# The gates' modulation rows summed by VectorE instead of TensorE in a hybrid mixer block

### Which function is being tuned?

```python
mx = (silu(c) @ w_mod + b_mod)[:, None, :]        # 1024 -> 6 * 1024
sh1, sc1, g1, sh2, sc2, g2 = split(mx, 6)
hx = modulate(rmsnorm(x, g_norm1), sh1, sc1)      # sh1, sc1: wanted first
px = hx @ w_in        # columns: A 3*512, q, k, v 512 each, Hyena 3*512, conformer 2*512, gates 4*1024
...                   # attention over a window and the context, two convolutions, a long convolution
merged = sum(sigmoid(gate_b) * (z_b @ w_b) for b in (A, attention, Hyena, conformer))
x = x + g1 * (merged @ w_o)                       # g1, g2: a row, the same for every token
x = x + g2 * swiglu(modulate(rmsnorm(x, g_norm2), sh2, sc2))   # sh2, sc2: columns
```

### What was edited?

The chunks "row" become chunks "late" 8 to 15, which VectorE sums into eight tiles `macc` (before: one), and TensorE keeps only the sum over the partitions (`gate_row_sum`). VectorE's chunks now stand one behind each of the pieces 1 to 6 of u and two behind the last (before: four in u), four behind the keys' norm (as before, then of other columns), and one in each of the last four heads. The loads are placed anew, four of them behind gate chunks; ScalarE's copies of the strips go, a load of the residual's tile moves from before the own chunks into head 5, and a few tiles have new places.

```diff
 CHUNKS = [("mod", j) for j in range(6)] + [("u", 0), ("mod", 6), ("mod", 7)]
-CHUNKS += [("u", 1), ("late", 0), ("u", 2), ("u", 3), ("late", 1)]
-CHUNKS += [("late", 2), ("kv", 0), ("kv", 1), ("late", 3), ("kv", 2), ("kv", 3)]
-CHUNKS += [("late", j) for j in range(4, 8)] + [("q", j) for j in range(2)] + [("own", j) for j in range(3 * NB)]
+CHUNKS += [("u", 1), ("late", 0), ("late", 1), ("u", 2), ("late", 2), ("u", 3)]
+CHUNKS += [("late", 3), ("late", 4), ("late", 5), ("kv", 0), ("late", 6), ("late", 7), ("kv", 1), ("kv", 2)]
+CHUNKS += [("late", 8), ("kv", 3)] + [("late", j) for j in range(9, 12)]
+CHUNKS += [("q", j) for j in range(2)] + [("own", j) for j in range(3 * NB)]
 for _h in range(HEADS):
     CHUNKS += [("gate", 2 * _h), ("gate", 2 * _h + 1)]
-    if _h == 1:
-        CHUNKS += [("row", 0), ("row", 1)]
-    if _h >= 2:
-        CHUNKS += [("row", _h)]
+    CHUNKS += [("late", j) for j in {4: (12,), 6: (13,), 7: (14, 15)}.get(_h, ())]
     if _h == 3:
...
 SLOTS = 3
-JOINS = {("own", 2): 10, ("own", 3): 8, ("own", 8): 9, ("row", 0): 3, ("row", 1): 4, ("gate", 4): 12,
-         ("gate", 5): 13, ("gate", 10): 5, ("branch", 0): 11,
+JOINS = {("own", 2): 10, ("own", 3): 8, ("own", 8): 9, ("gate", 3): 3, ("gate", 4): 4, ("gate", 5): 12,
+         ("gate", 6): 13, ("gate", 10): 5, ("branch", 0): 11,
          ("branch", 6): 6, ("branch", 7): 7, ("wo", 0): 8, ("fi", 3): 9, ("fo", 0): 10}
-LEAVES = {("gate", 1): 8, ("gate", 2): 9, ("gate", 6): 10, ("gate", 8): 12, ("row", 4): 13, ("branch", 1): 11}
+LEAVES = {("gate", 1): 8, ("gate", 2): 9, ("gate", 6): 10, ("gate", 8): 12, ("gate", 10): 13, ("branch", 1): 11}
...
         tap_t = at("tap_t", 189, [P, 2, DB])
-        macc = at("macc", 193, [P, DB])
+        macc = [at(f"macc{g}", kb, [P, DB]) for g, kb in enumerate((193, 193, 193, 195, 193, 112, 114, 156))]
         dl = at("dl", 197, [P, DB])
...
         qsq = at("qsq", 22, [P, DB])
-        qT = at("qT", 156, [P, NB, P])
+        qT = at("qT", 197, [P, NB, P])
         ksq = at("ksq", 158, [P, DB])
...
         z_hi = {b: at(f"z_hi{b}", kb, [P, NB, P], F32R) for b, kb in ((Z_A, 62), (Z_CF, 66), (Z_NA, 36), (Z_HY, 64))}
-        lrow2 = [at(f"lrow2_{i}", kb, [P, DB]) for i, kb in enumerate((197, 158))]
...
         a_pt = at("a_pt", 188.5, [P, KEYS])
-        lnt = at("lnt", 112, [P, 4, P])
-        lnq = at("lnq", 114, [P, NB, P])
+        lnt = at("lnt", 158, [P, 4, P])
+        lnq = at("lnq", 195, [P, NB, P])
...
         s_lsum = sem("s_lsum")
-        s_rcp = sem("s_rcp")
         s_rsum = sem("s_rsum")
...
         s_csg = sem("s_csg")
-        s_csl = sem("s_csl")
         s_cs = sem("s_cs")
...
                     sp.wait_ge(s_qtr, 1)
-                elif CHUNKS[n] == ("row", 0):
+                elif CHUNKS[n] == ("gate", 3):
...
                     sp.wait_ge(s_utr, NBLK)
-                elif CHUNKS[n] == ("gate", 4):
+                elif CHUNKS[n] == ("gate", 5):
...
                     o = 5 * HALF + 2 * (4 * g + i)
-                    mm = mmul(ps[:, o:o + 2], macc[:, i * P:(i + 1) * P], ones[:, 0:2], start=True, stop=True)
+                    mm = mmul(ps[:, o:o + 2], macc[g][:, i * P:(i + 1) * P], ones[:, 0:2], start=True, stop=True)
                 mm.then_inc(s_lsum, 1)
...
                     late_columns(0)
+                if s == 5:
+                    late_columns(1)
...
                         mm.then_inc(s_wused, 1)
-                    if part == 0 and sub == 1:
-                        late_columns(1)
+                    if part == 0 and sub < 2:
+                        late_columns(2 + sub)
...
-            late_columns(2)
             pe.wait_ge(s_kn, 1)
...
                 mm.then_inc(s_ktr, 1)
-            late_columns(3)
...
-            def gate_strips(m):
-                g, kh = divmod(m, 2)
-                place = arrived(pe, "row", m)
-                if m == 0:
+            def gate_row_sum(g):
+                pe.wait_ge(s_lacc, 5 + g)
+                if g:
+                    pe.wait_ge(s_rtaken, g)
+                else:
                     pe.wait_ge(s_zhy, 1)
-                    pe.wait_ge(s_csl, 1)
-                if kh == 0 and g:
-                    pe.wait_ge(s_rtaken, g)
-                strips(bank(7), place, kh).then_inc(s_used, 1)
-            def gate_row_sum(g):
-                pe.wait_ge(s_rcp, g + 1)
-                mmul(bank(7), ones, lrow2[g % 2][:, :], start=True, stop=True).then_inc(s_rsum, 1)
+                mmul(bank(7), ones, macc[4 + g][:, :], start=True, stop=True).then_inc(s_rsum, 1)
...
                     inverse()
-                if h == 1:
-                    gate_strips(0)
-                if h:
-                    gate_strips(h)
             values(HEADS - 1)
...
                 func(f_h[:, :], f_a[:, :], ACT.Sin).then_inc(s_fsin, 1)
-            def strips_out(g):
-                act.wait_ge(s_used, rank(WHERE["row", 2 * g + 1], read_by_pe))
-                if g >= 2:
-                    act.wait_ge(s_rsum, g - 1)
-                copy(lrow2[g % 2][:, :], bank(7)).then_inc(s_rcp, 1)
...
                 if t == 0:
-                    act.wait_ge(s_lacc, 2)
+                    act.wait_ge(s_lsum, 4)
                     act.wait_ge(s_kfold, 1)
...
                 copy(kT[:, c, :], bank(KT_BANK[c], width=KEYS)).then_inc(s_kT, 1)
-            act.wait_ge(s_lsum, 4)
-            act.dma_start(xo_t[:, :], xown).then_inc(s_xown, 16)
             act.wait_ge(s_qms, 1)
...
                     act.dma_start(modr[:, :, :], gbias).then_inc(s_gb, 16)
-                if h % 2:
-                    strips_out(h // 2)
                 if h == 4:
...
                     func(lnt[:, 1, :], lnt[:, 0, :], ACT.Abs_reciprocal_sqrt).then_inc(s_lr, 1)
+                    act.wait_ge(s_l2, 1)
+                    act.wait_ge(s_rsum, 1)
+                    act.dma_start(xo_t[:, :], xown).then_inc(s_xown, 16)
...
-            nc.vector.memset(csp[:, :, 1:2], 0.0).then_inc(s_csl, 1)
             def own_tokens():
...
-            def late(m, acc):
+            def late(m):
                 g, kh = divmod(m, 2)
+                acc = macc[g]
                 place = arrived(dve, "late", m)
-                if kh == 0 and g:
-                    dve.wait_ge(s_lsum, g)
+                if kh == 0 and g in (1, 2, 4):
+                    dve.wait_ge(s_lsum, (0, 1, 2, 0, 3)[g])
                 for k in range(4):
...
                        ALU.subtract).then_inc(s_clo, 1)
-                if s in (1, 2, 4, 7):
-                    late((1, 2, 4, 7).index(s), macc)
+                if s:
+                    late(s - 1)
+                if s == 7:
+                    late(7)
...
             signal(s_kfold)
+            dve.wait_ge(s_lsum, 4)
+            own.mark(tt(sh2[:, :], ps[:, 5 * HALF:5 * HALF + 2 * KT:2], vcol("bmod", 3 * KT, KT), ALU.add))
+            tt(aff2[:, :], ps[:, 5 * HALF + 2 * KT:5 * HALF + 4 * KT:2], vcol("bmod", 4 * KT, KT),
+               ALU.add).then_inc(s_mod1, 1)
+            own.wait()
+            dve.wait_ge(s_mod1, 1)
+            own.done(stt(out=aff2[:, :], in0=aff2[:, :], scalar=1.0, in1=vcol("g2", 0, KT), op0=ALU.add,
+                         op1=ALU.mult))
...
             ins.then_inc(s_kn, 1)
-            for m in range(4, 8):
-                late(m, macc)
-            dve.wait_ge(s_lsum, 4)
-            own.mark(tt(sh2[:, :], ps[:, 5 * HALF:5 * HALF + 2 * KT:2], vcol("bmod", 3 * KT, KT), ALU.add))
-            tt(aff2[:, :], ps[:, 5 * HALF + 2 * KT:5 * HALF + 4 * KT:2], vcol("bmod", 4 * KT, KT),
-               ALU.add).then_inc(s_mod1, 1)
-            own.wait()
-            dve.wait_ge(s_mod1, 1)
-            own.done(stt(out=aff2[:, :], in0=aff2[:, :], scalar=1.0, in1=vcol("g2", 0, KT), op0=ALU.add,
-                         op1=ALU.mult))
+            for m in range(8, 12):
+                late(m)
...
                 cf_taps(4)
+                if h >= 4:
+                    late(8 + h)
                 if h == 3:
...
             c = _rows(w_mod[:, late[i // 2]:late[i // 2] + HALF], 4 * h, 4)
-        elif kind == "row":
-            c = _rows(w_mod[:, late[4 + i // 2]:late[4 + i // 2] + HALF], 4 * h, 4)
         elif kind == "u":
...
         elif kind == "kv":
```

### Where does the old version spend its time?

The page is one execution under the profiler, slowest core; times in us unless marked ns, Lnnn a source line. Parts: engine busy times, 40 slices in busy tenths (PEclk is TensorE's granted clock), DMA queues, the critical chain, the costliest instruction groups (busy, mean ns, idle before and its releaser), DMA issues.

```text
span 572.8 us, 6531 instructions; the slowest of 8 cores (568.5 to 572.8 us)
## 1 busy us (share of the span) xinstructions
PE 548.1 (96%) x2506; PEld 390.2 (68%) x2506; DVE 404.2 (71%) x618; ACT 215.8 (38%) x254; POOL 100.7 (18%) x75
## 2 busy tenths in 40 slices
PE   3989999999999999989999999999999898999996
PEld 1334676768888888849878655455468666888885
DVE  3387967666759999243699888841229979988984
ACT  5564514210000020043110144444457478677762
POOL 0051043322333535000000100073080000000000
PEclk9999999999999999999999999999999899999999
DMA  8996552210422410759783699998779999999930
GB/s 225 337 343 227 145 195 74 73 74 0 133 89 74 146 67 7 220 180 317 269 295 124 185 322 346 337 328 279 232 275 299 343 344 346 346 346 322 344 135 37
DMA packets 21265, 125.80 MB, mean 220 GB/s; under 512 B 2161, under 2 KB 4337, under 8 KB 7410
## 3 DMA queue, kind: packets, MB, share of 16 engines
q1 hardware_dynamic: 19504, 120.62, 62.6%
q10 hardware_dynamic: 1730, 4.76, 2.9%
HBM read 124.85 MB, written 0.52 MB: 219 GB/s over the span
## 4 chain that ended last, share of the span: by engine, by line
PE 84%; DVE 9%; DMA 3%; ACT 2%; issue 2%; POOL 0%; SPq 0%; DVEq 0%; ACTq 0%; POOLq 0%
PE ps L746 15%; PE ps L747 15%; PE ps L748 15%; PE ps L838 11%; PE ps L887 8%; DVE raw_lo L1754 4%; PE ps L613 2%; PE ps L929 2%; PE ps L643 2%; PE ps L635 2%; PE ps L955 2%; DMA xr<-in_xc 2%; PE ps L696 2%; PE ps L697 1%; PE ps L905 1%
## 5 line engine op out<-in xcount | busy, mean ns | idle before, releaser
L1754 DVE TENSOR_TENSOR raw_lo<-raw,raw_hi 128x2048 fp32r<-128x2048 f32 x41 | 93.5, 2289 | 8.6 <-ACT raw_hi L1114 7.5
L1114 ACT ACTIVATE raw_hi<-raw 128x2048 fp32r<-128x2048 f32 x41 | 78.5, 1915 | 15.8 <-PE ps L748 15.8
L838 PE MATMUL ps<-raw,ho 128*128 128x512 f32 x144 | 66.0, 601 | 1.8 <-DMA raw<-in_w 1.8
L746 PE MATMUL ps<-h_hi,whi 128*128 128x512 f32 x128 | 52.2, 407 | 1.3 <-DVE h_lo L1433 0.7
L838 PEld LDWEIGHTS ps<-raw,ho 128*128 128x128 f32 x144 | 26.1, 190 | 37.7 <-issue 33.3
L748 PE MATMUL ps<-h_hi,wlo 128*128 128x512 f32 x128 | 49.9, 390 | 0.0
L747 PE MATMUL ps<-h_lo,whi 128*128 128x512 f32 x128 | 49.8, 389 | 0.0
L887 PEld LDWEIGHTS ps<-ho,raw 128*128 128x128 f32 x384 | 47.0, 190 | 3.8 <-issue 3.8
L887 PE MATMUL ps<-ho,raw 128*128 128x130 f32 (+1 forms) x384 | 47.5, 282 | 0.0
L746 PE MATMUL ps<-whi,h_hi 128*128 128x512 f32 x112 | 43.7, 390 | 0.0
L748 PE MATMUL ps<-whi,h_lo 128*128 128x512 f32 x112 | 43.6, 389 | 0.0
(11 more groups left out here) (253 smaller groups left out, 1019.1 us busy)
## 6 DMA issues: line engine op xcount, KB each, us to landing
raw<-in_w SPq DMA_DIRECT2D x99, 1024.0 KB, 10.7
mod_w<-in_w SPq DMA_DIRECT2D x8, 1024.0 KB, 21.1
xr<-in_xc SPq DMA_DIRECT2D x8, 512.0 KB, 13.5
a_b<-in_bias ACTq DMA_DIRECT2D x8, 320.0 KB, 10.0
xr<-in_xc SPq DMA_DIRECT2D x1, 1024.0 KB, 12.1
modr<-in_gbias ACTq DMA_DIRECT2D x1, 1024.0 KB, 13.7
w_sb<-in_w SPq DMA_DIRECT2D x1, 768.0 KB, 11.6
ho<-in_xc SPq DMA_DIRECT2D x1, 632.0 KB, 14.6
```

The lines of the kernel that those rows point to most:

```text
L746: mmul(o, a_hi, b_hi, start=start, stop=False)
L838: mm = mmul(o, x[:, k0 + k, :], place[:, k * width:(k + 1) * width], start=start and k == 0, stop=stop and k == n - 1)
L1114: return nc.scalar.activation(o, i, f, **kw)
L1754: tt(raw_lo[SLOT[WHERE[kind, i]]][:, :], place[:, :], hi_place(kind, i)[:, :].bitcast(F32), ALU.subtract).then_inc(s_lod, 1)
```

### How fast was the old version?

| | |
|---|---|
| time, median of 3 runs | 573.97 us (573.89 to 574.91) |
| the profiled execution: its time, its span | 574.64 us, 572.8 us |
| spans of the 8 cores | 568.5 to 572.8 us |
| TensorE matmul, weight load | busy 548.1 us (96%), 390.2 us (68%) |
| VectorE | busy 404.2 us (71%) |
| ScalarE, GpSimd | busy 215.8 us (38%), 100.7 us (18%) |
| memory read | 124.85 MB, 219 GB/s over the span |
| chain that ended last | PE 84%, DVE 9%, DMA 3%, ACT 2%, issue 2% |

### What was predicted before the run?

TensorE was taken to bound the kernel where the change acts; 7.9 + 1.8 - 0.5 = 9.2 us off, said as 8.5 us because loads may lose a part, gave 565.5 us, range 562.5 to 570.0.

### Did it help?

Run time went up by 1.4%.

| | before | after |
|---|---|---|
| time, median of 5 runs | 573.89 us (573.46 to 574.91) | 582.04 us (581.5 to 594.07) |
| ratio, 95% interval | | 1.0141 [1.0128, 1.0154] |
| span of the slowest core | 572.8 us | 580.4 us |
| TensorE matmul busy | 548.1 us | 542.0 us |
| VectorE busy | 404.2 us | 443.3 us |

The kernel became 1.4% slower; 565.5 us was forecast, with 562.5 to 570.0 us as the range.

A forecast was written before the change was run, and what follows sets the result against it.

The forecast's parts named there:

- one chunk in 3.11 us in each of the last four heads: In the last four heads VectorE idles 7.34 us before the next scores, so a landed chunk's 3.1 us count as nothing.
- Strips off TensorE, 7.9 us: In the eight heads' stage, eight strips of modulation rows leave TensorE's chain of waits: 7.9 us off.
- Four more chunks for VectorE within the Hyena products (u), for nothing: Within u, four more chunks cost VectorE 12.4 us where it is some six tenths busy; counted as nothing.
- The load that TensorE waited for at the query product, 1.8 us: At the query product, a chunk's load no longer waits for VectorE's slot, so TensorE's idle time goes: 1.8 us off.
- The last chunk, 0.5 us: In the last head, the last chunk now stands ahead of the last row sum: 0.5 us set aside as cost.
- The prediction's rival: Late chunks hold VectorE 7.9 us beyond its idle time in two heads, giving 580.6 us; chance of slower 0.07.

### Why was the prediction wrong?

Chunks 12 to 15 are the four that VectorE sums in the last four heads, one in each; TensorE needs chunk 15, the last one, for the last sum over the partitions (the last row sum), which stands ahead of the branches. A time given for a changed kernel is the 573.89 us of before times the ratio measured beside it.

**The main cause.** The prediction let VectorE sum one chunk in 3.11 us in each of the last four heads and set 0.5 us aside for the last one. The last one took 13.91 us, because GpSimd was splitting two chunks of the branches' weights at that time and the two engines take turns, one whole operation each, where VectorE reads two tiles of SBUF. TensorE stood idle for 11.8 us, waiting for that sum. With GpSimd's splits held back until the sums were done, the sums took 3.11 us and the kernel 575.6 us instead of 582.0. With the partial sums of the last two chunks in PSUM, and GpSimd working beside them, the last chunk took 3.1 us and the kernel 572.3 us. The encounter is thus worth 9.8 us, more than the whole of the measured loss of 8.2 us.

**That agrees with a rule.** The Trainium skill (SBUF — State Buffer, "Who interferes with whom") states that VectorE and GpSimd share one pair of SBUF ports, taken as a lock for a whole instruction: a VectorE instruction with two SBUF inputs contends with a GpSimd instruction that reads SBUF, and one with at most one SBUF input, outside the two-port modes, does not. The sums in SBUF (1.80, 4.88, 2.26, 4.87 us) and in PSUM (0.75 to 0.78 us, beside the same GpSimd operations) are what this rule says.

**Strips off TensorE, 7.9 us: right.** The prediction took the eight strips of modulation rows off TensorE at their whole length. By the end of the first gate chunk of head 6 TensorE was 5.9 us ahead (396.5 against 402.4 us), and the first six of the eight strips had cost 5.8 us in the chain of waits (1.85 + 0.99 + 1.00 + 1.00 + 1.00). Summing twelve of the sixteen chunks on VectorE and leaving the last four to TensorE gave 3.9 us for strips worth 3.8 us.

**Four more chunks for VectorE within the Hyena products (u), for nothing: right, if less easily than said.** The two chunks behind the last piece of u took 8.8 us instead of about 6.2, beside GpSimd's splits, and VectorE's next long piece of work, its fold of the spectra, ended at 206.7 instead of 202.7 us. TensorE waited 0.3 us for what stands behind it.

**The load that TensorE waited for at the query product, 1.8 us: the wait went, most of the gain did not come.** TensorE no longer waits for that load, but it waits 1.8 us in two goes for ScalarE's copies of the values, where it waited 1.0 us before. The first of the core's own chunks starts at 258.36 us, before at 258.39 us; as u began 0.4 us later in this trace (58.48 against 58.10 us), the stretch between them became 0.4 us shorter and not 1.8. The step took one wait off and did not look at the next one that ends there.

**The last chunk, 0.5 us: this step failed.** It cost TensorE 11.8 us of idle time. The duration of 3.11 us came from a row of a stretch in which GpSimd was idle. The trace of before had three warnings: 28 of the same operations with 0.75 us as the median and 2.77 us as the longest, GpSimd's splits from 417 to 430 us, just where the last chunk was to go, and another operation of VectorE on two tiles of SBUF that took 2.34 us beside them and 0.68 us where GpSimd was done. Even with nothing in the way 0.5 us was too little: 1.0 us of TensorE's idle time was left with the sums in PSUM, and 1.7 us on the cores where VectorE had not waited for chunk 14.

**Late loads: foreseen as the way to slower, and small in waits.** The prediction's rival had VectorE held by two loads in a row, for 15.8 us in all. The trace shows waits of 2.6 and 4.2 us for chunks 13 and 14; the first costs nothing, the second about 1.8 us of TensorE's time. Chunk 15 was there in time. So the kernel went to the other side by another mechanism, and that the rival's 580.6 us is near the measured 582.0 is luck.

**The slower clock, 3.1 us: a term that the prediction did not have.** With the gap ahead of the last row sum filled with matmuls, the stretch from the row sum to ScalarE's copy of the sixth branch chunk took 7.32 us at the full clock, and 10.43 us in the kernel after, which starts it at half. The 11.8 us of waiting are not needed for it: with the sums in PSUM that wait was 1.0 us, and the same stretch took 10.42 us. In each of these kernels the clock was at half by about 421.5 us, behind waits of 1.0 to 1.4 us of TensorE around the last head. In part they came with the late chunk 14: on cores where it landed in time, 0.8 us stood where the 1.4 us is. In the kernel with the last four chunks left to TensorE there was no such wait, and the clock read 1.00 throughout. Whether the long wait alone would have lowered the clock, no run separates.

The sum as measured, from the end of the heads to ScalarE's first split of the branch chunks: 7.9 us off for the strips, 1.8 us on for chunk 14 (TensorE was 6.1 us ahead at the end of its last values, 419.53 against 425.60 us), 11.8 us on for the last sum, 2.9 us on for the slower clock (from TensorE's last values to that copy it takes 18.6 us, before 3.9 us, and 11.8 us of the difference is the idle time), which makes 8.6 us on; that copy starts at 438.17 us, before at 429.52 us, 8.65 us later. Behind it the kernel after regains about 1 us, and the spans differ by 7.6 us. The 1.8 and the 2.9 us are remainders of these readings, not measured by themselves.

**What stays open.** Without the encounter the kernel is at 572.3 us and not at 565. Its trace shows 3.4 us of TensorE's idle time around the last head, the 3.1 us of the slower clock, and a split of VectorE that is 1.9 us longer. As an estimate, 573.9 - 7.9 + 3.4 + 3.1 gives 572.5 us, so the first two would explain the rest; no run took them away one by one. Placing the late chunks earlier took VectorE's wait for chunk 14 away, left waits of 0.8 and 1.7 us of TensorE and a lowered clock, and gave one core a wait of 2.2 us for a gate chunk; its time could not be told from that of the kernel without it.

### What carries over to other kernels?

Idle time on an engine is room for work only if nothing else uses what that work uses: before VectorE gets two-input SBUF work, look at what GpSimd does in that very stretch, and at the longest duration of the operation in the trace, not only at its median. Where they must overlap, keep one operand in PSUM. The last item of a list that is spread over a loop stands directly ahead of its consumer; price it by itself. Where a change opens gaps in TensorE's work, even short ones, give its slower clock a term.

### What did the runs show of the hardware that was not expected?

- VectorE and GpSimd alternate by whole operations: each 0.75 us sum waited for one GpSimd operation of 1.9 to 4.8 us, so four sums took 13.91 us. GpSimd itself lost little: 13.87 instead of 12.94 us for its four operations.
- A one-input operation is held up as well when it goes from SBUF to SBUF: the scaling of 128x512 float32 took 4.35 us (from 381.65 us) beside a GpSimd split that ended at 385.72 us, and 0.49 us without one. Into PSUM it takes 0.76 us, longer than 0.49; a run of that form beside GpSimd was not made. The Trainium skill (SBUF — State Buffer, "Who interferes with whom") counts `tensor_scalar` among the operations that can enter a two-port mode; the 0.49 us, against 0.76 us for two inputs of the same size, fit it.
- The granted clock fell to 0.50 (1.2 GHz) behind waits of TensorE of only 0.98, 1.41 and 1.03 us (sums in PSUM, slowest core), and TensorE then worked for 5.9 us before it was back, as it did behind the wait of 11.8 us; on another core of the same run (core 2, waits of 0.75 and 1.72 us) it was 2.7 us. The last row sum took 2.04 us at that clock, and 0.86 us where TensorE had been kept at work.
